# Recurrent-gate path of a hybrid decoder trunk: gates over three PSUM banks, three conv buffers, second batch of inverses in its own buffers

### Which function is being tuned?

```python
def rg_lru(x, wa, ba, wx, bx, lam):
    xh = x.reshape(B_, S_, LRU_HEADS, LRU_HEAD_DIM)
    r = jax.nn.sigmoid(jnp.einsum('bshi,hij->bshj', xh, wa).reshape(B_, S_, W) + ba)
    i = jax.nn.sigmoid(jnp.einsum('bshi,hij->bshj', xh, wx).reshape(B_, S_, W) + bx)
    log_a = -LRU_C * r * jax.nn.softplus(-lam)
    a = jnp.exp(log_a)
    mult = jnp.sqrt(-jnp.expm1(2.0 * log_a))
    b = mult * (i * x)
    # h_t = a_t h_(t-1) + b_t
    _, h = lax.associative_scan(combine, (a, b), axis=1)
    return h

# hybrid_layer
h = rmsnorm(x, norm_w)
lru_x, lru_z, dn_qkv, dn_z, dn_b, dn_a = split(h @ w_in)
xc = causal_dwconv(lru_x, lru_conv_w) + lru_conv_b
y_lru = gated_rmsnorm(rg_lru(xc, ...), lru_z, lru_norm_w)      # per head
# gated DeltaNet: in each chunk a unit lower triangular T is solved against values and keys
u = triangular_solve(T, v_beta);  w = triangular_solve(T, k_beta * exp(gc))
y = concat([y_lru, y_dn]);  out = rmsnorm(x + y @ w_out)
```

### Which lines change?

The transposed head goes to a bank of its own (the second half of pair3), gate r to both banks of pair2, the first half of gate i to the first half of pair3, and its second half to the first bank of pair2, once r has been read. The conv output has three buffers in place of two. TensorE makes r and the first half of i after the projection of the next head, the second half of i after three matmuls of the one after that, and the transpose of head l-2 behind the gates of head l-1. ScalarE reads r first, then i in halves, with the high part of the next weights between them; squares, norms and outputs of a head move one head later. The second batch of inverses gets its own three buffers, and its rows are spread over the loop and the first DeltaNet head; consumers that waited for both batches wait for the first.

```diff
 INV_DVE = ((6, 0, 4), (7, 4, 8), (8, 8, 12))
-INV_POOL = ((0, 0, 12, 12, 15), (1, 0, 15, 15, 21), (2, 0, 21, 26, 31),
-            (3, 1, 0, 0, 5), (4, 1, 5, 9, 13), (5, 1, 13, 17, 20),
-            (6, 1, 20, 23, 26), (7, 1, 26, 28, 31))
+INV_POOL = ((0, 0, 12, 17), (1, 0, 17, 23), (2, 0, 23, 31),
+            (3, 1, 0, 5), (4, 1, 5, 8), (5, 1, 8, 11), (6, 1, 11, 14), (7, 1, 14, 17))
+INV_PRE = (17, 20, 23)
 LEVEL_MM, LEVEL_ACT, LEVEL_DVE = 7, 3, 4
+LRU_GATE_STEPS = 3
...
         w_lo = [sb(f"w_lo{i}", [P, KT * P], F32R) for i in range(2)]
-        work = [sb(f"work{i}", [P, S]) for i in range(5)]
+        work = [sb(f"work{i}", [P, S]) for i in range(6)]
         dg_blk = sb("dg_blk", [P, S])
         dg_inv = sb("dg_inv", [P, S])
+        dg_blk1 = sb("dg_blk1", [P, S])
+        dg_inv1 = sb("dg_inv1", [P, S])
+        dg_tmp1 = sb("dg_tmp1", [P, B32 * B32 // 4])
         zs = sb("zs", [P, 2 * D])
...
         w_raw = w_raw01 + [work[4]]
-        dg_tmp = zz[:].rearrange("p c i -> p (c i)")
+        inv_blk = [dg_blk, dg_blk1]
+        inv_mat = [dg_inv, dg_inv1]
+        inv_tmp = [zz[:].rearrange("p c i -> p (c i)"), dg_tmp1]
         decay = [work[0], work[1]]
...
         q_diagonal = work[3][:, 0:P]
-        xc = [work[3], work[4]]
+        xc = [work[3], work[4], work[5]]
         lru_r, lru_a, lru_i = work[0], work[1], work[2]
...
         qq_ps = pair3[:, HALF + 3 * P:HALF + 4 * P]
-        gate_ps = [pair2, pair3]
+        gate_i_ps = [pair3[:, 0:HALF], pair2[:, 0:HALF]]
+        gate_r_ps = pair2
         chain_ps = [pair2[:, i * P:(i + 1) * P] for i in range(4)]
...
         def h_turn_ps(l):
-            return turn_ps[0] if l == NH - 1 else pair3[:, 0:P]
+            return turn_ps[0] if l == NH - 1 else pair3[:, HALF:HALF + P]
         def h_junk_ps(l):
-            return turn_ps[3] if l == NH - 1 else pair3[:, P:2 * P]
+            return turn_ps[3] if l == NH - 1 else pair3[:, HALF + P:HALF + 2 * P]
...
-        inv_v = dg_inv[:].rearrange("p (i s) -> p i s", s=B32)
-        blk_v = dg_blk[:].rearrange("p (j i) -> p j i", i=B32)
+        inv_v = [m[:].rearrange("p (i s) -> p i s", s=B32) for m in inv_mat]
+        blk_v = [m[:].rearrange("p (j i) -> p j i", i=B32) for m in inv_blk]
         inv_steps = 2 * (B32 - 1)
...
                 rows, cols = B32 - 1 - j, j + 1
-                tmp = dg_tmp[:, 0:rows * cols].rearrange("p (i s) -> p i s", s=cols)
+                tmp = inv_tmp[b][:, 0:rows * cols].rearrange("p (i s) -> p i s", s=cols)
                 if j == 0:
...
                     eng.wait_ge(inv_step, n)
-                ops.tensor_tensor(tmp, blk_v[:, j, j + 1:].unsqueeze(2).to_broadcast([P, rows, cols]),
-                                  inv_v[:, j, 0:cols].unsqueeze(1).to_broadcast([P, rows, cols]), ALU.mult) \
+                ops.tensor_tensor(tmp, blk_v[b][:, j, j + 1:].unsqueeze(2).to_broadcast([P, rows, cols]),
+                                  inv_v[b][:, j, 0:cols].unsqueeze(1).to_broadcast([P, rows, cols]), ALU.mult) \
                     .then_inc(inv_step, 1)
                 eng.wait_ge(inv_step, n + 1)
-                ops.tensor_tensor(inv_v[:, j + 1:, 0:cols], inv_v[:, j + 1:, 0:cols], tmp, ALU.subtract) \
+                ops.tensor_tensor(inv_v[b][:, j + 1:, 0:cols], inv_v[b][:, j + 1:, 0:cols], tmp, ALU.subtract) \
                     .then_inc(inv_step, 1)
...
                 eng.wait_ge(inv_step, inv_steps * (b + 1))
-                ops.tensor_copy(dg_blk[:].rearrange("p (s i) -> p i s", i=B32), inv_v).then_inc(inv_turned, 1)
+                ops.tensor_copy(inv_blk[b][:].rearrange("p (s i) -> p i s", i=B32), inv_v[b]).then_inc(inv_turned, 1)
...
                 def blocks_load(b):
                     sp_eng.wait_ge(gram_out, 16 * QB * INV_HEADS * (b + 1))
-                    if b > 0:
-                        sp_eng.wait_ge(inv_out, 32 * b)
-                    sp_eng.dma_start(dg_blk[:], gram_blocks[INV_HEADS * b:INV_HEADS * (b + 1)]
+                    sp_eng.dma_start(inv_blk[b][:], gram_blocks[INV_HEADS * b:INV_HEADS * (b + 1)]
                                      .rearrange("h q c j i -> (h q c) (j i)")).then_inc(blk_in, 16)
                 def blocks_store(b):
...
                     sp_eng.wait_ge(inv_turned, b + 1)
-                    sp_eng.dma_start(inv_blocks[heads].rearrange("h q c i s -> (h q c) (i s)"), dg_inv[:]) \
+                    sp_eng.dma_start(inv_blocks[heads].rearrange("h q c i s -> (h q c) (i s)"), inv_mat[b][:]) \
                         .then_inc(inv_out, 16)
-                    sp_eng.dma_start(invT_blocks[heads].rearrange("h q c s i -> (h q c) (s i)"), dg_blk[:]) \
+                    sp_eng.dma_start(invT_blocks[heads].rearrange("h q c s i -> (h q c) (s i)"), inv_blk[b][:]) \
                         .then_inc(inv_out, 16)
...
                 def gate_weights(l):
                     if l >= 2:
-                        sp_eng.wait_ge(lru_gated, 2 * (l - 1))
+                        sp_eng.wait_ge(lru_gated, LRU_GATE_STEPS * (l - 1))
                     sp_eng.dma_start(wg[l % 2][:], t["w_gate"][l]).then_inc(wg_in[l % 2], 16)
...
                     if l == 2:
+                        blocks_load(1)
+                    if l == 3:
                         blocks_store(0)
-                        blocks_load(1)
                     if l == 5:
...
                 load(v_unit(2), t["w_v"][2])
-                blocks_store(1)
                 diagonals(1)
...
                             load_o(n)
+                    if s == 0:
+                        blocks_store(1)
                     if s == 3:
...
                 def identity(b):
-                    if b > 0:
-                        pool.wait_ge(inv_out, 32 * b)
-                    nc.gpsimd.memset(dg_inv[:], 0.0).then_inc(inv_start, 1)
+                    nc.gpsimd.memset(inv_mat[b][:], 0.0).then_inc(inv_start, 1)
                     pool.wait_ge(inv_start, 2 * b + 1)
-                    nc.gpsimd.memset(dg_inv[:, 0:S:B32 + 1], 1.0).then_inc(inv_start, 1)
+                    nc.gpsimd.memset(inv_mat[b][:, 0:S:B32 + 1], 1.0).then_inc(inv_start, 1)
                 def gated_input(l):
-                    pool.wait_ge(lru_sig, 2 * l + 2)
-                    nc.gpsimd.tensor_tensor(lru_i[:], lru_i[:], xc[l % 2][:], ALU.mult).then_inc(lru_ix, 1)
+                    pool.wait_ge(lru_sig, LRU_GATE_STEPS * (l + 1))
+                    nc.gpsimd.tensor_tensor(lru_i[:], lru_i[:], xc[l % 3][:], ALU.mult).then_inc(lru_ix, 1)
...
                         nc.gpsimd.memset(xx[:], 0.0).then_inc(xx_zero, 1)
+                    low(x_unit(l + 1) if l + 1 < NH else v_unit(0))
                     if l >= 2:
                         gated_input(l - 2)
-                    _, batch, first, half, last = INV_POOL[l]
-                    inverse(pool, nc.gpsimd, batch, first, half)
-                    low(x_unit(l + 1) if l + 1 < NH else v_unit(0))
                     if l < 2:
                         clear_lower(NH - 2 + l, x_unit(l + 1))
+                    _, batch, first, last = INV_POOL[l]
                     if batch == 1 and first == 0:
                         identity(1)
-                    inverse(pool, nc.gpsimd, batch, half, last)
+                    inverse(pool, nc.gpsimd, batch, first, last)
+                low(v_unit(1))
                 gated_input(NH - 2)
-                low(v_unit(1))
+                inverse(pool, nc.gpsimd, 1, *INV_PRE[0:2])
                 gated_input(NH - 1)
                 low(v_unit(2))
+                inverse(pool, nc.gpsimd, 1, *INV_PRE[1:3])
                 for s in range(NH):
...
                             low(v_unit(s + 3))
+                        if s == 0:
+                            inverse(pool, nc.gpsimd, 1, INV_PRE[2] + k, INV_PRE[2] + k + 1)
...
                 def lru_tap(l):
-                    if l >= 2:
-                        act.wait_ge(h_turned, l - 1)
+                    if l >= 3:
+                        act.wait_ge(h_turned, l - 2)
                     if l == 0:
                         act.wait_ge(stat_step, STATS * NH)
-                    first_tap(conv_x(l), x_unit(l), xc[l % 2][:], pp[l % 2][:], LRU_TAP + (TAPS - 1) * NH + l,
+                    first_tap(conv_x(l), x_unit(l), xc[l % 3][:], pp[l % 2][:], LRU_TAP + (TAPS - 1) * NH + l,
                               LRU_B + l)
-                def lru_gates(l):
+                def lru_gates(l, next_unit):
...
                         act.wait_ge(attn_ready, NH)
-                    for n, (dst, gate, col) in enumerate(((lru_i, gate_ps[1], LRU_BX), (lru_r, gate_ps[0], LRU_BA))):
-                        act.wait_ge(lru_gated, 2 * l + n + 1)
-                        nc.scalar.activation(dst[:], gate[:], ACT.Sigmoid, bias=par[:, col + l:col + l + 1]) \
-                            .then_inc(lru_sig, 1)
+                    else:
+                        act.wait_ge(lru_h, l)
```

(101 more changed lines are left out.)

### Where does the old version spend its time?

One profiled execution on the slowest core, in us unless ns is written; L12 is line 12 of the kernel. 1 busy time (PEld: TensorE's weight loads), 2 busy tenths in 40 slices (PEclk: granted clock), 3 DMA queues, 4 the chain that ended last, 5 costly groups with the idle time before them and its releaser, 6 DMA issues.

```text
span 619.0 us, 8691 instructions; the slowest of 8 cores (611.8 to 619.0 us)
## 1 busy us (share of the span) xinstructions
PE 546.7 (88%) x3270; PEld 417.0 (67%) x3270; DVE 403.4 (65%) x696; ACT 340.9 (55%) x528; POOL 264.2 (43%) x217
## 2 busy tenths in 40 slices
PE   3669999999999989868898799999999999998773
PEld 1235778788787866546566467887877878787551
DVE  1896667977798997667757686645456465545423
ACT  3643476665466545747677469365555554555531
POOL 0856242443334559978998522032113021223340
PEclk9769999999999999989989799998999999896896
DMA  8502345743556213050211301322211320131300
GB/s 209 183 0 69 110 123 154 174 141 117 140 179 157 74 44 85 1 178 8 59 42 43 111 9 33 85 67 52 78 41 44 118 50 1 41 137 39 97 2 34
DMA packets 38457, 51.49 MB, mean 83 GB/s; under 512 B 25552, under 2 KB 27024, under 8 KB 38416
## 3 DMA queue, kind: packets, MB, share of 16 engines
q1 hardware_dynamic: 38416, 50.94, 28.8%
HBM read 47.22 MB, written 3.70 MB: 82 GB/s over the span
## 4 chain that ended last, share of the span: by engine, by line
PE 46%; DVE 21%; POOL 12%; ACT 9%; DMA 6%; issue 5%; SPq 1%; ACTq 0%; DVEq 0%; POOLq 0%
PE pp L1445 10%; POOL w_lo L572 6%; PE pp L1423 5%; PE pair L1637 4%; PE pair L1539 4%; PE pair L1461 4%; PE pair L1743 3%; DVE work L1137 3%; PE pair L1759 3%; DVE work L992 3%; PE pp L1566 3%; DMA w_raw<-in_w_q 3%; ACT w_hi L664 2%; PE pair L1764 2%; POOL dg_inv L415 2%
## 5 line engine op out<-in xcount | busy, mean ns | idle before, releaser
L572 POOL TENSOR_TENSOR w_lo<-w_raw,w_hi 128x1024 fp32r<-128x1024 f32 x33 | 78.9, 2391 | 166.4 <-ACT w_hi L664 164.0
L1423 PE MATMUL pp<-hT_hi,w_hi 128*128 128x512 f32 x256 | 105.0, 410 | 7.2 <-DVE hT_lo L1000 3.4
L1423 PE MATMUL pp<-hT_hi,w_lo 128*128 128x512 f32 x256 | 102.6, 401 | 0.0
L1423 PE MATMUL pp<-hT_lo,w_hi 128*128 128x512 f32 x256 | 101.1, 395 | 0.0
L572 POOL TENSOR_TENSOR w_lo<-work,w_hi 128x1024 fp32r<-128x1024 f32 x16 | 38.2, 2387 | 99.8 <-ACT w_hi L664 99.8
L842 ACT ACTIVATE work<-pair 128x128 f32<-128x128 f32 x64 | 17.8, 278 | 93.7 <-PE pair L1759 93.5
L1423 PEld LDWEIGHTS pp<-hT_hi,w_hi 128*128 128x128 f32 x256 | 48.9, 191 | 26.5 <-POOL hT_lo L579 6.9
L664 ACT ACTIVATE w_hi<-w_raw 128x1024 fp32r<-128x1024 f32 x41 | 43.1, 1052 | 29.8 <-PE pp L1423 14.4
L1423 PEld LDWEIGHTS pp<-hT_hi,w_lo 128*128 128x128 f32 x256 | 49.5, 193 | 10.0
L1423 PEld LDWEIGHTS pp<-hT_lo,w_hi 128*128 128x128 f32 x256 | 48.8, 191 | 10.6 <-issue 1.2
L1445 PE MATMUL pp<-hT_hi,w_hi 128*128 128x512 f32 x128 | 55.1, 430 | 0.7 <-DVE work L1056 0.7
(11 more groups left out here) (225 smaller groups left out, 1283.2 us busy)
## 6 DMA issues: line engine op xcount, KB each, us to landing
work<-in_w_o SPq DMA_DIRECT2D x11, 512.0 KB, 3.6
grams<-in_xT SPq DMA_DIRECT2D x8, 512.0 KB, 11.9
w_raw<-in_w_k SPq DMA_DIRECT2D x8, 512.0 KB, 4.5
w_raw<-in_w_z SPq DMA_DIRECT2D x8, 512.0 KB, 4.9
work<-in_w_z SPq DMA_DIRECT2D x8, 512.0 KB, 4.3
work<-gc_rows SPq DMA_DIRECT2D x8, 512.0 KB, 6.6
w_raw<-in_w_x SPq DMA_DIRECT2D x8, 512.0 KB, 4.3
w_raw<-in_w_v SPq DMA_DIRECT2D x8, 512.0 KB, 3.8
```

What stands on the lines that cost most here:

```text
L572: nc.gpsimd.tensor_tensor(w_lo[buf][:], w_raw[RAWS[unit][0]][:], w_hi[buf][:].bitcast(F32), ALU.subtract).then_inc(lo_split[buf], 1)
L1423: mm = nc.tensor.matmul(dst[:, cols], w[buf][:, d * P:(d + 1) * P], h[:, d, cols], start=(r == 0), stop=(r == PASSES * KT - 1))
```

### How long did it take before?

| | us |
|---|---|
| median of 3 timed runs | 623.14 (620.25 to 623.55) |
| the profiled execution's own time | 620.82 |
| its span on the slowest core (5) | 619.0 |
| spans of the 8 cores | 611.8 to 619.0 |
| TensorE matmuls busy | 546.7 (88%) |
| VectorE busy | 403.4 (65%) |
| ScalarE busy | 340.9 (55%) |
| GpSimd busy | 264.2 (43%) |
| first gate matmul of the recurrent heads | 238.2 |
| gates of head 6 start | 348.3 |
| gates of head 7 start | 368.9 |
| six scans of 1,024 columns on the chain, shortest and longest | 2.30 and 4.35 |
| exp's table load to the end of the scan, heads 2 and 4 | 10.5 and 10.3 |
| GpSimd busy in the first DeltaNet head (409 to 439 us) | 7.14 |

### What did the forecast say?

The prediction took a ScalarE and VectorE ring of 16.2 us a recurrent head, not TensorE, to bind the changed loop. It summed 623.1 - 14 (loop) + 1 (moved inverses) = 610 us, range 602 to 617.

### What happened to the run time?

Faster: a run takes 1.4% less time than it did.

The changed kernel took 612.98 and 615.04 us; against the kernel before the ratio is 0.9864, 95% interval 0.9819 to 0.9908, so it is faster by 1.4%, or about 8.5 us of 623. The prediction said 610 us, 602 to 617; 0.9864 x 623.14 is 614.7.

What follows compares the result with a forecast made beforehand.

Steps and rivals of the forecast that it cites:

- its 110.1 us of before: Recurrent loop, first gates to the seventh: 110.1 us before the change, forecast to become 15 + 5 x 16.2 = 96.
- a ring of ScalarE and VectorE: Recurrent heads: sigmoid of r waits for the previous scan; about 5.0 plus 11.9 us (quieter heads 10.4), estimated 16.2 a head.
- The stretch between heads 6 and 7: Last stretch of the recurrent loop, 20.6 us: still waits for the scan of head 6, gain perhaps nothing.
- 1 us for the inverses: First delta-rule head: second-batch inverse steps moved there, where GpSimd was busy 7.1 of 30 us; charged 1 us.
- its strongest way to the other side: Slower GpSimd, scan and ScalarE order stretch loop ring to 18.3 us; inverses, late store delay delta-rule heads; 624 us, no separate chance.
- -14 and +1: Whole kernel: about 14 us less in the recurrent loop, 1 us more for moved inverses, from 623.1 to 610 us.

### Why the prediction held the time, and which of its steps failed

**What bounded the loop, and the main cause.** The prediction said that TensorE stood still in each recurrent head because its transpose waited for that head's scan, and that moving the transpose behind the next projection and gates, with a third conv buffer, frees it. That is the main cause of the gain. From the gates of head 0 to those of head 6 it took 93.7 us instead of 109.9, while the whole kernel went to 0.9864 of the time before (0.9819 to 0.9908). With the transpose alone put back between matmul 44 and 45 the same heads took 124.9 us and the kernel 648.9; with only the third conv buffer taken away they took 110.0 us and the kernel 632.8 (one run each). With the rest of the change in place, each of the two parts is worth nothing without the other, since the wait only changes its place: to the transpose (16.3 us in five heads) in the one case, to the sigmoid of r (19.2 us in seven) in the other.

**The clock in the loop.** The prediction did not name the clock. Its heads after the change were reckoned at full clock, its 110.1 us of before held two stretches at 1.2 GHz and a part of a third. Of the 16.2 us gained, 11.3 are idle time of TensorE and 4.9 are busy time that shrank from 93.6 to 88.7 us with the granted clock at 1.00. So part of the forecast gain was right without its reason being given.

**The period of a head.** Here a step failed. The prediction put a ring of ScalarE and VectorE (the sigmoids of a head wait for the scan of the head before, and its own scan for them) at 16.2 us a head, by adding the sigmoid's table load of 1.28 us behind the scan, and said that this ring binds and not TensorE. A head took 15.6 us. The table load waits for the matmuls of r and runs while the scan ends (286.79 to 288.07, the scan until 287.41), so only 0.66 us of it lay behind the scan. What bound was TensorE's own order: 14.9 us of work and 0.7 us of wait for the sigmoid of r before the second half of gate i. With that half moved six matmuls later the wait vanished, a wait for the scan of up to 1.2 us came up, and the heads behind the first took 15.5 us: the ring was there, but at about 15.5, hardly below TensorE's order. The loop therefore gained 16.2 us where about 14 were forecast.

**The stretch between heads 6 and 7.** The prediction took 20.6 us before, read on one core at a granted clock of 0.91, and no gain. The median core lost 2.3 us (19.3 to 21.6). At full clock it took 20.8 us (19.1 to 19.3 before); TensorE waited 1.8 us in it for ScalarE's first block copy, where 0.6 us stood before, and 0.7 us for the sigmoid of r. These waits are read from the trace and were not tested:

```profile
PE pp L1591 <- ACT zz L827: 1.8, 1, 1.8
```

**The entry to the DeltaNet heads.** This step was missing from the sum, and it took the largest part back. The prediction costed what moved for the recurrent heads and 1 us for the inverses; it did not ask where the output scaling of head 6, now one head later, would land. It landed on VectorE between the last scan and the two products that write vo, which the first solve of the DeltaNet heads reads, beside a 2.4 us instruction of GpSimd, and took 2.39 us. From the gates of head 7 to the first solve it became 23.3 us instead of 20.6. With that one call moved behind the products it was 22.1 us; with the sigmoid table loaded early as well it was 21.4. The remaining 0.8 us is not settled. From the first to the second solve it became 5.3 us instead of 4.3 even at full clock, because VectorE's taps for the next value head end later and a value projection waits for them (taps until 376.86 us, projection at 376.96; before the change 389.21 and 389.63; read from the program and these times). That stayed so with the call moved behind the products, where it still stands ahead of the taps; no run took it out of their way.

The Trainium skill, SBUF — State Buffer, section Who interferes with whom, says that a `tensor_scalar` can use the port pair which VectorE shares with GpSimd, and that the loser "fully blocks", while an operation with at most one input in SBUF, outside such a mode, does not contend. The traces here agree: the scaling, from SBUF to SBUF, ended within 0.1 us of GpSimd's instruction both times (2.39 us and 1.20 us), and the product with one operand in PSUM took 0.68 us beside such an instruction (404.34 us in the trace of the change) and 0.68 us with none beside it (401.55 us).

**The low clock behind it.** The granted clock was 1.00 on every core from 240 to 340 us, where the kernel before fell to 1.2 GHz three times on each core between 250 and 353 us, for 3 to 7 us. It then fell once or twice on each core between 344 and 388 us, in or right behind the stretches in which TensorE waits. Five cores had it between the first and the second solve, and those took 7.4 to 8.3 us where the other three took 5.3. With the scaling moved, six of eight cores showed no low clock there and none between heads 6 and 7, and the kernel ran at 0.9791 of before (0.9726 to 0.9856). With the transpose put back, TensorE waited about 3.3 us for the scan in a head, and seven of eight cores fell to 1.2 GHz in nearly every head. That TensorE's idle time brought the low clock is what these traces suggest; no run changed the idle time alone. The Trainium skill, TensorE: Matmul & The Clock Gate, section HAM oscillation, ties such drops to gaps in TensorE's work; the traces agree so far that the loop with 0.7 us of wait a head had no drop and the kernel with a shorter entry had fewer.

**The inverses.** The prediction charged 1 us, and its strongest way to the other side had the moved inverses and their late store delay the DeltaNet heads. With rows 17 to 30 of the second batch left out the entry took 23.3 us, as with them, and the rest of the first DeltaNet head 21.9 us at full clock, as with them; the time was 0.9841 (0.9769 to 0.9913). That is no cost that can be told from none. The late store was in that kernel too. It is on the chain that ended last, near 410 us, but the DeltaNet heads after it were no longer than before (193.4 and 194.5 us from head 1 to TensorE's last matmul).

**The sum.** -14 and +1 were forecast, 610 us. On the median core the runs gave -16.2 in the loop and +5.2 of waits at full clock behind it (+1.5 between heads 6 and 7, +2.7 at the entry, +1.0 from the first to the second solve), +3.7 by the low clock there, -1.1 after that and -0.7 ahead of the loop: about -9, and 614.7 us by the ratio of the slowest cores. That the range held the time is in part luck: the loop's gain was under-estimated by 2 us, and 9 us of losses behind it were not seen.

### What carries over to other kernels?

When a loop is skewed by one more stage, price its epilogue too: each small operation that moves one iteration later lands somewhere after the loop, and at the end of VectorE's queue a 0.3 us operation became 2.4 us beside GpSimd and stood ahead of what TensorE needs. A buffer and a new order that break the same cycle were worth nothing singly here, so test each by taking only it away. Behind a loop whose waits have gone, look for the waits that are left, and for the granted clock beside them. In a ring, add an operation only from the moment at which its own last input is there: a table load that runs during the scan is no part of the path behind it.

### What did the runs show of the hardware?

One size is worth keeping: VectorE's product of two SBUF operands (L1140, 128x1024) took 2.57 to 2.84 us in seven heads of the changed kernel, against 1.23 us in the eighth, where no GpSimd instruction ran beside it (361.30 us in the same trace). In the kernel before the same product took 1.23 to 3.02 us, and only one of the eight was above 1.7. In six of the seven heads the i*x product of GpSimd covers its start, as here (293.16 to 295.57):

```profile
293.16 2.41 POOL L616 TENSOR_TENSOR work<-work 128x1024 f32<-128x1024 f32 x1
...
294.08 2.57 DVE L1140 TENSOR_TENSOR pair<-work 128x1024 f32<-128x1024 f32 x1 [2.11 <-ACT work L776]
```

It ends 1.08 us after that instruction, beside an inverse row of GpSimd that takes 1.55 us there (295.52 us; 0.54 us for the same shape at 375.94), and it sits 1.3 us longer in the ring that now nearly binds. The Trainium skill, SBUF — State Buffer, section Who interferes with whom, says that two inputs in SBUF contend with a GpSimd instruction that reads SBUF; these times agree.
